# A two-layer encoder on one core: the hi and lo split of each weight chunk, in one piece or in two halves

## The chip, the cores and the metric

One core of one Trainium2 chip runs the whole program in one launch. The metric is device time in microseconds (us). The kernel before took 1776.52 us (median of 3 runs, 1774.86 to 1776.69).

## The reference

The reference runs two encoder layers over 256 positions of width 1024, in f32. Layer 0 mixes with two attentions side by side (grouped-query and latent), then applies a dense SwiGLU; layer 1 mixes with dilated attention, then sends each position to 2 of 8 SwiGLU experts. Both end with a gated embedding. Most of the bytes are the experts' weights: three matrices of 1024 x 3584 for each of eight experts.

```python
for i in range(DEPTH):
    a = rms_norm(h, mix_pre_g[i])
    m = mixer_gqa_mla(a, ...) if i % 2 == 0 else mixer_dilated(a, ...)
    h = h + rms_norm(m, mix_post_g[i])
    a = rms_norm(h, ffn_pre_g[i])
    f = swiglu(a, ...) if i % 2 == 0 else moe_swiglu(a, ...)   # experts: top 2 of 8
    h = h + rms_norm(f, ffn_post_g[i])
    gate = jax.nn.sigmoid(rms_norm(h, ple_gate_norm_g[i]) @ ple_w_gate[i])
    e = (p[i] @ ple_w_proj[i]) * gate
    h = h + rms_norm(e, ple_post_g[i])
```

## The kernel before

Every large product is taken with three matmuls in a reduced f32 format (`mm3`, L1391): each operand is split into a rounded part, hi, and what is left, lo, and the three products hi x lo, hi x hi and lo x hi are summed in PSUM (L1394 to L1396).

All weights pass through one stream of *chunks*, in one fixed order that is set when the program is written (`chunks`, L340 to L374). A chunk is 128 partitions by up to 2048 columns: one, two or four k-tiles (row blocks of 128 of the weight matrix) side by side. A k-tile is 1184 wide in the first eight chunks, 768 and 1024 in the next two, 1024 in a chunk of two tiles, and 512 in a chunk of four. Four engines handle chunk n:

- SP issues its load into one of 5 slots of `raw` (`load`, L376). From the sixth chunk on it waits until chunk n-5 has been split.
- ScalarE (ACT) copies `raw` to `whi`, which rounds it (`chunk_hi`, L385), when the load has landed and TensorE has done with chunk n-4, whose place in `whi` it takes (there are 4).
- VectorE (DVE) writes `wlo` = `raw` - `whi` (`chunk_lo`, L394), when the copy is done.
- TensorE (PE) waits for that (`chunk`, L402), multiplies, and counts the chunk as used on its last matmul.

```python
act.activation(whi[:, n % SPLIT, 0:w], raw[:, n % RAW, 0:w], ACT.Copy).then_inc(whi_ok, 1)
dve.tensor_tensor(wlo[:, n % SPLIT, 0:w], raw[:, n % RAW, 0:w], whi[:, n % SPLIT, 0:w].bitcast(F32),
                  ALU.subtract).then_inc(split_ok, 1)
pe.wait_ge(split_ok, n + 1)
```

ACT and DVE run their instructions in the order in which they are written, and do much else beside the split: norms, softmax, SiLU, the copies out of PSUM. Where the split of a chunk stands among this is written by hand: in the attention of layer 0 at steps 11 and 14 (`SPLIT_AT`, `heads_T` at L768 and L1135), in the feed-forward stages three chunks ahead of PE (`LEAD`).

An expert is 42 chunks: for each of seven blocks of 512 hidden columns two chunks of gate weights, two of up weights (four k-tiles each) and two of down weights (two k-tiles each), gate and up of a block ahead of down of the block before. An expert with at most 128 positions runs the *plain* code (`expert` at L842, L1284 and L1699), 12 matmuls of 512 columns for a chunk, with the positions as the stationary side. One with more runs the *full* code (`full_expert` at L875, L1315 and L1741), with both position blocks. Both stand in the program for each expert, and ACT and DVE branch over the one that isn't taken (L907 to L910, L1354 to L1357). In this run seven experts are plain and the fourth is full.

In a plain expert DVE also multiplies SiLU(gate) by up (L1299) and splits the transposed hidden block (`hidden_lo`, L1269), both behind the split of a later chunk; PE waits for that hidden split before the down chunks of the block.

Behind the last expert the rows of all experts are gathered, weighed and added (`weigh` at L837, `combine` at L1279), the embedding is transposed and split (`embedding_lo`, L1020), and layer 1 ends.

## Time and profile before

| | |
|---|---|
| median of 3 runs | 1776.52 us |
| the profiled execution | 1772.77 us, its span on the core 1770.5 us |
| PE busy | 1684.2 us (95% of the span) |
| DVE busy | 1225.3 us (69%) |
| ACT busy | 1044.4 us (59%) |
| chain that ended last | PE 88%, DVE 6%, ACT 3%, DMA 2% |
| split of the chunks, DVE L399 | 422 instructions, 955.2 us |
| split of the chunks, ACT L392 | 422 instructions, 798.9 us |

The profiled execution lies 3.75 us below the median, and 2.27 us of it lie outside the span. The chain that ended last is followed back from the last instruction of the program; the time that a line has there, and not its busy time, is what the program waited for it. A row of the timeline begins with its start and its duration in us; in brackets stands how long the engine had been idle, and what ended that.

### The profile page before, as it was taken

The page shows a single profiled execution, that of the slowest core. Times are in us where ns is not written, and L with a number is a line of the kernel's source. Part 1 is how long each engine was busy: PE and PEld are TensorE (multiplying, and loading weights), DVE is VectorE, ACT ScalarE, POOL GpSimd, SP SyncE. Part 2 cuts the span into 40 slices and gives each one's busy share as a digit, 9 for nine tenths or more (in the row PEclk, how much of TensorE's full clock was granted, in tenths as well). Part 3 has the DMA queues.
Part 4 walks back from the last instruction along what each step waited for, and adds up shares of the span by engine and source line. Part 5 has one row for each costly group of instructions (what it writes and reads, how often), then busy time and mean ns, then how long its engine had stood idle before and what let it go on. Part 6 is the DMA issues. An engine that isn't in the chain of part 4 may idle for free.

```text
span 1770.5 us, 21476 instructions
## 1 busy us (share of the span) xinstructions
PE 1684.2 (95%) x8903; PEld 1429.8 (81%) x8903; DVE 1225.3 (69%) x989; ACT 1044.4 (59%) x930; POOL 36.8 (2%) x48
## 2 busy tenths in 40 slices
PE   6889999998999799999999999999999999999986
PEld 6658999986887678878888999998888888887865
DVE  4746545455655488888888644445888888888884
ACT  4636443345444367777777544434777777776763
POOL 0200000000000010000000000000000000002000
PEclk9989999998999899999999999999999999999998
DMA  7624555552661189999999855556999999999960
GB/s 271 258 78 179 187 176 185 191 190 95 214 200 50 47 322 381 356 379 382 362 393 379 288 190 190 181 182 221 356 371 364 393 363 378 382 356 391 394 254 25
DMA packets 190484, 467.16 MB, mean 264 GB/s; under 512 B 7566, under 2 KB 7616, under 8 KB 190368
## 3 DMA queue, kind: packets, MB, share of 16 engines
q1 hardware_dynamic: 183472, 440.62, 69.3%
q0 software_dynamic: 5680, 20.75, 3.1%
q10 hardware_dynamic: 1216, 4.21, 0.6%
q8 instruction: 77, 1.26, 0.3%
q14 instruction: 39, 0.32, 0.0%
HBM read 449.82 MB, written 15.73 MB: 263 GB/s over the span
## 4 chain that ended last, share of the span: by engine, by line
PE 88%; DVE 6%; ACT 3%; DMA 2%; issue 1%; POOL 0%; ACTq 0%; DVEq 0%; POOLq 0%
PE ps L1394 27%; PE ps L1396 27%; PE ps L1395 27%; PE ps L1374 4%; DVE wlo L399 2%; PE ps L1696 1%; ACT whi L392 1%; PE ps L1455 1%; DVE xn L965 1%; DVE h L967 1%; DMA raw<-in_moe_w_gate 1%; DMA raw<-in_moe_w_down 1%; DVE xTl L933 1%; DVE arena L952 0%; ACT arena L608 0%
## 5 line engine op out<-in xcount | busy, mean ns | idle before, releaser
L399 DVE TENSOR_TENSOR wlo<-raw,whi 128x2048 fp32r<-128x2048 f32 (+1 forms) x422 | 955.2, 2269 | 396.9 <-ACT whi L392 395.6
L392 ACT ACTIVATE whi<-raw 128x2048 fp32r<-128x2048 f32 (+1 forms) x422 | 798.9, 1898 | 398.6 <-PE ps L1396 368.0
L1394 PE MATMUL ps<-wlo,fr_arena 128*128 128x512 f32 (+1 forms) x1428 | 565.7, 396 | 13.3 <-DVE fr_arena L933 12.0
L1396 PE MATMUL ps<-whi,fr_arena 128*128 128x512 f32 (+1 forms) x1428 | 561.3, 393 | 0.0
L1395 PE MATMUL ps<-whi,fr_arena 128*128 128x512 f32 (+1 forms) x1428 | 558.4, 391 | 0.0
L1394 PEld LDWEIGHTS ps<-wlo,fr_arena 128*128 128x128 f32 x1428 | 269.2, 189 | 71.2 <-DVE wlo L399 6.1
L1396 PEld LDWEIGHTS ps<-whi,fr_arena 128*128 128x128 f32 x1428 | 269.1, 188 | 58.7
L1395 PEld LDWEIGHTS ps<-whi,fr_arena 128*128 128x128 f32 x1428 | 269.4, 189 | 57.0
L1394 PE MATMUL ps<-xTl,whi 128*128 128x256 f32 x896 | 254.6, 284 | 3.4 <-DVE xTl L933 3.3
L1396 PE MATMUL ps<-xTh,wlo 128*128 128x256 f32 x896 | 254.4, 284 | 0.0
L1395 PE MATMUL ps<-xTh,whi 128*128 128x256 f32 x896 | 254.3, 284 | 0.0
L1394 PEld LDWEIGHTS ps<-xTl,whi 128*128 128x128 f32 x896 | 170.5, 190 | 4.5 <-DVE xTl L933 3.5
L1395 PEld LDWEIGHTS ps<-xTh,whi 128*128 128x128 f32 x896 | 170.6, 190 | 0.4
L1396 PEld LDWEIGHTS ps<-xTh,wlo 128*128 128x128 f32 x896 | 170.6, 190 | 0.0
L1394 PE MATMUL ps<-wlo,xTh 128*128 128x512 f32 (+2 forms) x304 | 119.6, 393 | 10.6 <-DVE xTl L933 5.4
L1396 PE MATMUL ps<-whi,xTl 128*128 128x512 f32 (+2 forms) x304 | 118.4, 389 | 0.0
L1395 PE MATMUL ps<-whi,xTh 128*128 128x512 f32 (+2 forms) x304 | 118.2, 389 | 0.0
L1394 PEld LDWEIGHTS ps<-wlo,xTh 128*128 128x128 f32 x304 | 58.7, 193 | 23.4 <-DVE wlo L399 5.5
L608 ACT ACTIVATE fr_arena<-arena 128x512 fp32r<-128x512 f32 (+1 forms) x46 | 28.5, 629 | 72.0 <-DVE arena L1042 55.0
L1396 PEld LDWEIGHTS ps<-whi,xTl 128*128 128x128 f32 x304 | 58.5, 193 | 11.4
L1395 PEld LDWEIGHTS ps<-whi,xTh 128*128 128x128 f32 x304 | 58.7, 193 | 10.9
L852 ACT ACTIVATE arena<-ps 128x512 f32<-128x512 f32 x49 | 29.3, 599 | 34.7 <-PE ps L1396 34.6
(193 smaller groups left out, 875.4 us busy)
## 6 DMA issues: line engine op xcount, KB each, us to landing
raw<-in_moe_w_gate SPq DMA_DIRECT2D x112, 1024.0 KB, 6.8
raw<-in_moe_w_up SPq DMA_DIRECT2D x112, 1024.0 KB, 7.3
raw<-in_moe_w_down SPq DMA_DIRECT2D x112, 1024.0 KB, 6.8
raw<-in_dil_w_qkv SPq DMA_DIRECT2D x18, 1024.0 KB, 5.1
raw<-in_ffn_w_gate SPq DMA_DIRECT2D x14, 1024.0 KB, 5.1
raw<-in_ffn_w_up SPq DMA_DIRECT2D x14, 1024.0 KB, 5.1
raw<-in_ffn_w_down SPq DMA_DIRECT2D x14, 1024.0 KB, 4.9
raw<-in_ple_w_gate SPq DMA_DIRECT2D x8, 1024.0 KB, 5.8
```

Of the source, the lines that this page charges most:

```text
L392: act.activation(whi[:, n % SPLIT, 0:w], raw[:, n % RAW, 0:w], ACT.Copy).then_inc(whi_ok, 1)
L399: dve.tensor_tensor(wlo[:, n % SPLIT, 0:w], raw[:, n % RAW, 0:w], whi[:, n % SPLIT, 0:w].bitcast(F32), ALU.subtract).then_inc(split_ok, 1)
L608: return act.activation(out, in_, ACT.Copy, scale=scale)
L852: act.activation(msg, bank(0), ACT.Silu).then_inc(moe_silu, 1)
L933: dve.tensor_tensor(out, whole, hi.bitcast(F32), ALU.subtract).then_inc(ok, 1)
L965: link(dve.tensor_tensor(xn[:, t, :], y(t), gb[:, g, :], ALU.mult))
L967: dve.scalar_tensor_tensor(out=h[:, t, :], in0=xn[:, t, :], scalar=prstd[:, t:t + 1], in1=h[:, t, :], op0=ALU.mult, op1=ALU.add).then_inc( ...
L1374: return pe.matmul(out_, lhsT, rhs, start=start, stop=stop)
L1394: pe.matmul(out_, lh, rl, start=start, stop=False, skip_group_check=True)
L1395: pe.matmul(out_, lh, rh, start=False, stop=False, skip_group_check=True)
L1396: return pe.matmul(out_, ll, rh, start=False, stop=stop, skip_group_check=True)
L1455: q = pe.transpose(ps[:, T_BANK[u % 2], to * P:(to + 1) * P], probs(u)[:, a * P:(a + 1) * P], ident)
```

## The change

The hi copy and the lo subtraction of a chunk become two instructions each, on the first and the second half of its columns, so 422 of each become 844. `whi_ok` and `split_ok` now count halves. DVE's first half waits only for ACT's first half. PE waits at the chunk's start for its first half, and for the second (`second_half`) ahead of the first matmul that reads the upper half of the k-tiles; for a chunk of one k-tile, where the halves are halves of the columns, it waits for both at the start, as before. SP's load waits, as before, until both halves of chunk n-5 are split. Loads, slots and matmuls, and the order of the chunks, stay as they are.

```diff
--- before.py
+++ after.py
@@ -375,12 +375,13 @@
 
         def load(eng, n, source, tiles, width):
             if n >= RAW:
-                eng.wait_ge(split_ok, n - RAW + 1)
+                eng.wait_ge(split_ok, 2 * (n - RAW + 1))
             dst = raw[:, n % RAW, 0:tiles * width].rearrange("p (k n) -> p k n", k=tiles)
             eng.dma_start(dst, source).then_inc(slot_in[n % RAW], 16)
 
-        def width_of(n):
-            return chunks[n][1] * chunks[n][2]
+        def halves_of(n):
+            w = chunks[n][1] * chunks[n][2]
+            return slice(0, w // 2), slice(w // 2, w)
 
         def chunk_hi(act, n):
             if n >= len(chunks):
@@ -388,20 +389,25 @@
             act.wait_ge(slot_in[n % RAW], 16 * (n // RAW + 1))
             if n >= SPLIT:
                 act.wait_ge(chunk_used, n - SPLIT + 1)
-            w = width_of(n)
-            act.activation(whi[:, n % SPLIT, 0:w], raw[:, n % RAW, 0:w], ACT.Copy).then_inc(whi_ok, 1)
+            for cols in halves_of(n):
+                act.activation(whi[:, n % SPLIT, cols], raw[:, n % RAW, cols], ACT.Copy).then_inc(whi_ok, 1)
 
         def chunk_lo(dve, n):
             if n >= len(chunks):
                 return
-            dve.wait_ge(whi_ok, n + 1)
-            w = width_of(n)
-            dve.tensor_tensor(wlo[:, n % SPLIT, 0:w], raw[:, n % RAW, 0:w], whi[:, n % SPLIT, 0:w].bitcast(F32),
-                              ALU.subtract).then_inc(split_ok, 1)
+            for i, cols in enumerate(halves_of(n)):
+                dve.wait_ge(whi_ok, 2 * n + i + 1)
+                dve.tensor_tensor(wlo[:, n % SPLIT, cols], raw[:, n % RAW, cols], whi[:, n % SPLIT, cols].bitcast(F32),
+                                  ALU.subtract).then_inc(split_ok, 1)
 
         def chunk(pe, n, tiles, width):
-            pe.wait_ge(split_ok, n + 1)
+            pe.wait_ge(split_ok, 2 * n + (2 if tiles == 1 else 1))
             return [w[:, n % SPLIT, 0:tiles * width].rearrange("p (k n) -> p k n", k=tiles) for w in (whi, wlo)]
+
+        def second_half(pe, n, tiles, k, first):
+
+            if first and tiles > 1 and k == tiles // 2:
+                pe.wait_ge(split_ok, 2 * n + 2)
 
         def expert_chunk(e):
             return C_MOE + N_FFN * e
@@ -1409,6 +1415,7 @@
                 for t in range(T):
                     for j, (a, b) in enumerate(banks):
                         for k in range(tiles):
+                            second_half(pe, n, tiles, k, t == j == 0)
                             q = mm3(ps[:, starts[t] + j, 0:b - a], lhs(k, t), at(w, k, slice(a, b)),
                                     first and k == 0, last and k == tiles - 1)
                     if done is not None and t == 0:
@@ -1496,6 +1503,7 @@
                 for t in range(T):
                     for j, (a, b) in enumerate(HALVES):
                         for k in range(PK):
+                            second_half(pe, n0, PK, k, t == j == 0)
                             q = mm3(ps[:, 2 * t + j, :], at((pTh, pTl), k, slice(t * P, (t + 1) * P)),
                                     at(w, k, slice(a, b)), k == 0, k == PK - 1)
                     if l == 0 and t == 0:
@@ -1510,6 +1518,7 @@
                             normalised(3 * l + 2, t, 4)
                         for j, (a, b) in enumerate(HALVES):
                             for k in range(2):
+                                second_half(pe, n0 + 1 + i, 2, k, t == j == 0)
                                 q = mm3(ps[:, 4 + 2 * t + j, :], at(xT, 2 * i + k, slice(t * P, (t + 1) * P)),
                                         at(w, k, slice(a, b)), i == 0 and k == 0, i == 3 and k == 1)
                         if i == 3 and (l or t == 0):
@@ -1532,6 +1541,7 @@
                 w = chunk(pe, n, 4, FC)
                 for f in range(FT):
                     for k in range(4):
+                        second_half(pe, n, 4, k, f == 0)
                         q = mm3(ps[:, (0 if kind == "g" else 2) + f // 2, (f % 2) * SEQ:(f % 2 + 1) * SEQ],
                                 at(w, k, slice(f * P, (f + 1) * P)), at(xT, 4 * half + k),
                                 half == 0 and k == 0 and f % 2 == 0, half == 1 and k == 3)
@@ -1625,6 +1635,7 @@
                         if c >= 2 and half == 0:
                             pe.wait_ge(dil_rows_ok, 2 * c - 3 + t)
                         for k in range(4):
+                            second_half(pe, n, 4, k, t == 0)
                             q = mm3(ps[:, 2 * (c % 2) + t, :], at(xT, 4 * half + k, slice(t * P, (t + 1) * P)),
                                     at(w, k, slice(0, FC)), half == 0 and k == 0, half == 1 and k == 3)
                         if t == 0 and half:
@@ -1715,6 +1726,7 @@
                             at_least(pe, moe_y_ok, 2 * e)
                         for j2, (a, b) in enumerate(HALVES):
                             for k in range(2):
+                                second_half(pe, n, 2, k, j2 == 0)
                                 q = mm3(ps[:, 4 + j2, :], at((mhTh, mhTl), c % 2, slice((2 * half + k) * P, (2 * half + k + 1) * P)),
                                         at(w, k, slice(a, b)), c == 0 and half == 0 and k == 0,
                                         c == NFC - 1 and half == 1 and k == 1)
@@ -1729,6 +1741,7 @@
                         if half == 0:
                             at_least(pe, moe_silu if kind == "g" else moe_hidden, e * NFC + c)
                         for k in range(4):
+                            second_half(pe, n, 4, k, True)
                             q = mm3(bank(0 if kind == "g" else 1), at((xgh, xgl), 4 * half + k), at(w, k, slice(0, FC)),
                                     half == 0 and k == 0, half == 1 and k == 3)
                     q.then_inc(chunk_used, 1)
```

On **ACT**, where the plain code of the first expert begins (the first row is the branch on the number of positions), before:

```order
L907 COMPARE_AND_BRANCH
L392 ACTIVATE whi<-raw 128x2048 [waits chunk_used,slot_in0]
L852 ACTIVATE arena<-ps 128x512 [waits chunk_used]
L392 ACTIVATE whi<-raw 128x2048 [waits chunk_used,slot_in1]
L392 ACTIVATE whi<-raw 128x2048 [waits chunk_used,slot_in2]
L392 ACTIVATE whi<-raw 128x2048 [waits chunk_used,slot_in3]
L392 ACTIVATE whi<-raw 128x2048 [waits chunk_used,slot_in4]
```

and now:

```order
L913 COMPARE_AND_BRANCH
L393 ACTIVATE whi<-raw 128x1024 [waits chunk_used,slot_in0]
L393 ACTIVATE whi<-raw 128x1024
L858 ACTIVATE arena<-ps 128x512 [waits chunk_used]
L393 ACTIVATE whi<-raw 128x1024 [waits chunk_used,slot_in1]
L393 ACTIVATE whi<-raw 128x1024
L393 ACTIVATE whi<-raw 128x1024 [waits chunk_used,slot_in2]
L393 ACTIVATE whi<-raw 128x1024
L393 ACTIVATE whi<-raw 128x1024 [waits chunk_used,slot_in3]
L393 ACTIVATE whi<-raw 128x1024
L393 ACTIVATE whi<-raw 128x1024 [waits chunk_used,slot_in4]
L393 ACTIVATE whi<-raw 128x1024
```

The waits for the load and for PE stand on the first half alone, and the second follows it directly. Between two chunks everything else (L852, now L858) keeps its place.

On **DVE**, in the same place, the subtractions, the product SiLU x up (L1299, now L1305) and the split of the hidden block (L933, now L939), before:

```order
L1354 COMPARE_AND_BRANCH
L399 TENSOR_TENSOR wlo<-raw,whi 128x2048 [waits whi_ok] x3
L1299 TENSOR_TENSOR arena<-arena,ps 128x512 [waits chunk_used,moe_silu]
L399 TENSOR_TENSOR wlo<-raw,whi 128x2048 [waits whi_ok] x3
L933 TENSOR_TENSOR fr_arena<-ps,fr_arena 128x512 [waits moe_hidden_hi]
L399 TENSOR_TENSOR wlo<-raw,whi 128x2048 [waits whi_ok]
```

and now:

```order
L1360 COMPARE_AND_BRANCH
L400 TENSOR_TENSOR wlo<-raw,whi 128x1024 [waits whi_ok] x6
L1305 TENSOR_TENSOR arena<-arena,ps 128x512 [waits chunk_used,moe_silu]
L400 TENSOR_TENSOR wlo<-raw,whi 128x1024 [waits whi_ok] x6
L939 TENSOR_TENSOR fr_arena<-ps,fr_arena 128x512 [waits moe_hidden_hi]
L400 TENSOR_TENSOR wlo<-raw,whi 128x1024 [waits whi_ok] x2
```

Each subtraction has become two that each wait for ACT, and the two other instructions stand behind twice as many as before.

On **PE**, the first gate chunk of the second block in the first plain expert (12 matmuls, of which the first eight are shown), before:

```order
L1394 MATMUL ps<-wlo,fr_arena 128x512 [waits moe_silu,split_ok]
L1395 MATMUL ps<-whi,fr_arena 128x512
L1396 MATMUL ps<-whi,fr_arena 128x512
L1394 MATMUL ps<-wlo,fr_arena 128x512
L1395 MATMUL ps<-whi,fr_arena 128x512
L1396 MATMUL ps<-whi,fr_arena 128x512
L1394 MATMUL ps<-wlo,fr_arena 128x512
L1395 MATMUL ps<-whi,fr_arena 128x512
```

and now:

```order
L1400 MATMUL ps<-wlo,fr_arena 128x512 [waits moe_silu,split_ok]
L1401 MATMUL ps<-whi,fr_arena 128x512
L1402 MATMUL ps<-whi,fr_arena 128x512
L1400 MATMUL ps<-wlo,fr_arena 128x512
L1401 MATMUL ps<-whi,fr_arena 128x512
L1402 MATMUL ps<-whi,fr_arena 128x512
L1400 MATMUL ps<-wlo,fr_arena 128x512 [waits split_ok]
L1401 MATMUL ps<-whi,fr_arena 128x512
```

The seventh matmul, the first that reads the third k-tile, carries a wait of its own; no instruction is added on PE.

## Rows read from the trace of the kernel before

**Rows 1.** The page's chain that ended last: shares of the span by engine, then by line.

```profile
PE 88%; DVE 6%; ACT 3%; DMA 2%; issue 1%; POOL 0%; ACTq 0%; DVEq 0%; POOLq 0%
PE ps L1394 27%; PE ps L1396 27%; PE ps L1395 27%; PE ps L1374 4%; DVE wlo L399 2%; PE ps L1696 1%; ACT whi L392 1%; PE ps L1455 1%; DVE xn L965 1%; DVE h L967 1%; DMA raw<-in_moe_w_gate 1%; DMA raw<-in_moe_w_down 1%; DVE xTl L933 1%; DVE arena L952 0%; ACT arena L608 0%
```

**Rows 2.** Who waited for DVE's subtraction L399: us in total, times.

```profile
  PE ps L1394: 5.7, 2
```

**Rows 3.** Busy time and instructions by engine, granted clock, DMA, inside a plain expert.

```profile
800.00:850.00 50.00, 50.00 (x226) 41.17 (x225) 43.77 (x24) 37.24 (x24) 0.00 (x0) 1.00 1.03 382
```

**Rows 4.** Timeline of ACT, one block (six chunks) of a plain expert.

```profile
800.20 0.60 ACT L852 ACTIVATE arena<-ps 128x512 f32<-128x512 f32 x1 [0.77 <-PE ps L1396]
...
806.20 1.92 ACT L392 ACTIVATE whi<-raw 128x2048 fp32r<-128x2048 f32 x1 [0.83 <-PE ps L1396]
...
817.13 0.60 ACT L852 ACTIVATE arena<-ps 128x512 f32<-128x512 f32 x1 [0.77 <-PE ps L1396]
```

**Rows 5.** The split by shape: count, busy us, mean ns, idle us before it.

```profile
L392 ACT ACTIVATE whi<-raw 128x2048 fp32r<-128x2048 f32 x412 | 787.2, 1915 | 384.5 <-PE ps L1396 353.9 <-issue 8.7 <-DMA raw<-in_moe_w_up 8.3
...
L392 ACT ACTIVATE whi<-raw 128x1024 fp32r<-128x1024 f32 x1 | 1.1, 1061 | 1.7 <-PE ps L1396 1.7
...
L399 DVE TENSOR_TENSOR wlo<-raw,whi 128x2048 fp32r<-128x2048 f32 x412 | 941.3, 2290 | 385.4 <-ACT whi L392 384.0 <-issue 0.6
...
L399 DVE TENSOR_TENSOR wlo<-raw,whi 128x1024 fp32r<-128x1024 f32 x1 | 1.2, 1225 | 1.0 <-ACT whi L392 1.0
```

**Rows 6.** Timeline of DVE and PE at the first chunk of the program.

```profile
15.95 5.30 DVE L399 TENSOR_TENSOR wlo<-raw,whi 128x1184 fp32r<-128x1184 f32 x4 [0.81 <-ACT whi L392]
...
17.40 0.80 PE L1394 MATMUL ps<-wlo,xTh 128*128 128x512 f32 x1 [5.08 <-DVE wlo L399]
```

**Rows 7.** Timeline of DVE and PE at the two splits inside the attention of layer 0.

```profile
95.13 2.29 DVE L399 TENSOR_TENSOR wlo<-raw,whi 128x2048 fp32r<-128x2048 f32 x1 [2.17 <-ACT whi L392]
...
99.33 1.11 PE L1455 MATMUL ps<-tab,arena 128*128 128x128 f32 x4 [1.02 <-DVE arena L1003]
...
108.17 2.29 DVE L399 TENSOR_TENSOR wlo<-raw,whi 128x2048 fp32r<-128x2048 f32 x1 [2.17 <-ACT whi L392]
...
112.03 1.11 PE L1455 MATMUL ps<-tab,arena 128*128 128x128 f32 x4 [2.28 <-DVE arena L1003]
```

**Rows 8.** Timeline of ACT, DVE and PE behind the first expert; last row: the third.

```profile
755.36 1.92 ACT L392 ACTIVATE whi<-raw 128x2048 fp32r<-128x2048 f32 x1 [3.96 <-issue]
...
757.66 7.32 ACT L392 ACTIVATE whi<-raw 128x2048 fp32r<-128x2048 f32 x4
...
759.66 0.50 PE L1394 MATMUL ps<-wlo,fr_arena 128*128 128x512 f32 x1 [0.66 <-DVE wlo L399]
...
764.60 6.69 DVE L399 TENSOR_TENSOR wlo<-raw,whi 128x2048 fp32r<-128x2048 f32 x3
...
771.21 0.69 DVE L933 TENSOR_TENSOR fr_arena<-ps,fr_arena 128x512 fp32r<-128x512 f32 x1
...
772.00 0.47 PE L1394 MATMUL ps<-wlo,fr_arena 128*128 128x512 f32 x1 [0.60 <-issue]
...
996.97 1.91 ACT L392 ACTIVATE whi<-raw 128x2048 fp32r<-128x2048 f32 x1 [4.77 <-issue]
```

**Rows 9.** Timeline of DVE and PE in the last expert, behind the gather of rows.

```profile
1631.54 2.29 DVE L399 TENSOR_TENSOR wlo<-raw,whi 128x2048 fp32r<-128x2048 f32 x1 [0.28 <-ACT whi L392]
...
1634.58 0.47 PE L1394 MATMUL ps<-wlo,fr_arena 128*128 128x512 f32 x1 [2.65 <-DVE fr_arena L933]
```

**Rows 10.** Timeline of ACT, DVE and PE behind the last expert.

```profile
1714.27 2.17 ACT L608 ACTIVATE arena<-arena,rs 128x1024 f32<-128x1024 f32 x2
...
1720.03 2.29 DVE L399 TENSOR_TENSOR wlo<-raw,whi 128x2048 fp32r<-128x2048 f32 x1
...
1722.97 0.50 PE L1394 MATMUL ps<-wlo,fr_arena 128*128 128x512 f32 x1 [2.24 <-DVE fr_arena L933]
```

**Rows 11.** The page's smaller queue of instruction loads: packets, MB, share.

```profile
q14 instruction: 39, 0.32, 0.0%
```

## The prediction

> **What bounds the kernel now.** I read the chain of waits first. PE holds 88% of it; DVE's subtraction has 2% and ACT's hi copy 1% [rows 1], by these rounded shares some 53 us of the 1770.5 us span. That is the ceiling: only where a split lies on the chain can its form matter. Who waited for the subtraction says how little of it PE meets directly: 5.7 us in two places [rows 2]. The reader is to see in the stretch inside a plain expert that PE is busy for all of its 50 us, at a granted clock of 1.00 (the level of 2.4 GHz), with DVE busy for 43.77 us and ACT for 37.24 us beside it, and the DMA engines at a share of 1.03 [rows 3]. There ACT idles 0.83 us before a hi copy until PE has used an older chunk, and a block of six chunks takes 817.13 - 800.20 = 16.93 us, 2.82 us a chunk [rows 4]. So the split runs ahead and is held back by PE. Halves cannot make this stretch faster; they can make it slower only if DVE runs out of room. What can be won lies where the split has lost its lead.
>
> **What an instruction more costs.** A lone hi copy of 2048 columns takes 1915 ns and one of 1024 takes 1061; the subtractions take 2290 and 1225 [rows 5]. Two halves, each at a lone one's price, cost 207 ns more on ACT and 160 ns more on DVE: the upper bounds. Copies in a row cost less: four took 7.32 us, so each after the first took (7.32 - 1.92) / 3 = 1.80, 0.12 less than a lone one; three subtractions took 6.69, so 2.20 each after the first, 0.09 less [rows 8]. That gives the lower bounds, 0.09 us on ACT and 0.07 us on DVE for each chunk. I take these, since a second half follows its first directly, like the copies in those rows. Over 422 chunks that is 38 to 87 us of ACT and 30 to 68 us of DVE. Nearly all of it is hidden by PE: 50 us hold 17.7 chunks, so DVE's 43.77 us become 45.0 to 46.6 and ACT's 37.24 become 38.8 to 40.9, both below 50. If that cover goes, every microsecond counts (third rival).
>
> PE gets no instruction, only a wait on a matmul that exists. Met waits of the same kind stand at each chunk's start, and PE is busy for 50.00 of 50 us with them [rows 3], so I price a met one at nothing. Behind an unmet one the rest of the chunk is queued, but it waited longer before. SP's load waits for the same event as before, which comes earlier; the loads and their queue are otherwise as they were.
>
> **What a chunk without lead gains.** Before, hi and lo of a lone chunk took 1.92 + 0.03 + 2.29 = 4.24 us, as behind the first expert from 755.36 until PE starts at 759.66 [rows 8]. Now the first half is ready after 1.06 + 0.03 + 1.23 = 2.32 us (1.92 earlier), and both after 1.06 + 0.03 + (2.29 + 0.07) = 3.45 us (0.79 earlier). Place by place:
>
> - *Start.* PE waits 5.08 us for the first subtraction [rows 6]. This chunk is one k-tile, so PE needs both halves. What goes is half of the hi copy: 592 columns at (1915 - 1061) / 1024 = 0.83 ns, 0.49 us, less 0.07 on DVE: **-0.42 us**.
> - *Attention of layer 0.* DVE idles 2.17 us until ACT's hi copy is done, then subtracts for 2.29 us, with the maxima and the normalisation queued behind it; PE then waits 1.02 and 2.28 us for the latter [rows 7]. The subtraction ends 0.79 earlier; ACT's copy for PE, queued behind the hi, comes 0.09 later. **-0.70 us** twice.
> - *Behind the first expert.* ACT stands idle for 3.96 us that nothing in the profile explains but issue, and PE loses 0.66 us at 759.66 and 0.60 us at 772.00 [rows 8]. The first wait goes, as the first half is ready at 757.68. The second is for the hidden split at 771.21, behind six subtractions in a row; they begin 1.92 - 1.06 = 0.86 us earlier and take 6 x 0.07 = 0.42 longer. What is late next is thus still the hidden split: 1.26 us of waits become 0.82, **-0.44 us**.
> - *Last expert.* PE waits 2.65 us for the hidden split behind the subtraction of a chunk that has just landed, at 1631.54 [rows 9]: **-0.79 us**.
> - *Behind the last expert.* ACT's weighing at 1714.27 is queued behind the last expert's last hi copy, and DVE's embedding split behind two more subtractions with combines between them; PE waits 2.24 us for it at 1722.97 [rows 10]. These copies have long landed, so here the instruction more is paid: 0.09 + 2 x 0.07, **+0.23 us**.
>
> The sum is -0.42 - 1.40 - 0.44 - 0.79 + 0.23 = **-2.82 us**. The profiled execution (1772.77 us) would become 1769.95; the median lies 3.75 us above it, so I forecast **1773.7 us**, 0.16% less. A measurement of this kernel can tell about 0.2%, 3.55 us, from no change.
>
> **Code that grows.** Counted in the built program, ACT's plain code of an expert grows from 121 to 163 instructions and its full code from 139 to 181; DVE's from 72 to 114 and from 93 to 135. Behind each plain expert both engines branch over the full code. ACT stood idle on issue behind the first expert (3.96 us) and the third (4.77 us) [rows 8], and behind no other. I read these as code that was not there yet; the branch over it gets longer. The smaller instruction queue moved 0.32 MB in 39 packets, 8.2 KB each [rows 11]. The Trainium skill (Runtime: NRT & Kernel Launch, section Instruction fetch mechanics) says that an engine holds two blocks of 16 KiB, 256 instructions each, and that a taken branch whose target lies outside them waits for a fetch. By that rule a branch over 139 or 181 instructions reaches the next block at most, and the time would be the sum above; by the packets a block is half as large, the longer branch overshoots more often, and the first rival decides.
>
> **The rivals.**
>
> 1. *More stops for code give the gain back.* Three more come behind other experts, on ACT or DVE. A stop costs the 0.82 us that is left of the two waits behind the first expert. 3 x 0.82 = 2.5, so 1776.2 us. For it: the branch over ACT's full code already stops it, and DVE's new one (135) is about as long as ACT's old one. Against it: only two stops in the run, with none on DVE. Six stops give 1778.6; slower by over 0.2% needs eight at this price, or six at the old 1.26.
> 2. *The loads gain too.* In the last expert the chain runs through two loads, 1% of the span each [rows 1], which SP issues when a subtraction ends. If both came 0.79 earlier, and the stop behind the first expert vanished (0.82), the sum would be -2.82 - 1.58 - 0.82 = -5.2 us: 1771.3 us. Against it: DMA is saturated there (1.03 in the like stretch [rows 3]), so a load issued earlier would only queue longer.
> 3. *DVE becomes the bound of the plain experts*, slower than before. A block costs DVE 6 x 2.29 + 0.69 for the hidden split [rows 5, 8] and, I estimate, as much for the product of the same shape: 15.1 of 16.93 us [rows 4]. The room is 1.8 us, 0.30 us a chunk. From there on each 0.1 us costs 0.1 x 42 x 7 = 29 us. A pair that is 0.40 us dearer would give some 1803 us. Against it: the rows allow at most 0.16.
> 4. *The halves do nothing*: the split is far enough ahead everywhere but at the start, and the places above are held by something else that is late next: 1776 us.
>
> **How the numbers follow.** Forecast 0.42, rival 1 0.27, rival 2 0.18, rival 3 0.06, rival 4 0.07. Faster by over 0.2% are rival 2 and a small part of the forecast, if its places give 30% more than I took: 0.24. Slower are rival 3 and the tail of rival 1: 0.12. Within 0.2%: 0.64. The range reaches from rival 2 to six stops of rival 1, 1771.0 to 1779.0 us; the dearer bounds of the instruction more (0.21 on ACT, 0.16 on DVE) move the sum by 1.2 us at most (six subtractions at 0.09, the attention and the tail) and lie inside it. Left out is about 0.15.
>
> **What would show it.** Hi and lo at 844 instructions each, lone halves near 1.06 and 1.23 us, DVE's busy time up by 30 to 68 us. PE's matmuls inside a plain expert at the same pace, 16.93 us a block, with no idle time at the new wait. PE's first wait near 4.7 us instead of 5.08; its waits for the normalisation near 0.3 and 1.6 instead of 1.02 and 2.28; 1.9 instead of 2.65 in the last expert. Idle time of ACT or DVE on issue behind more experts speaks for rival 1; blocks longer than 16.93 us, with DVE busy throughout, for rival 3. The forecast is wrong if the median moves by more than 0.2% either way.

## The result

The changed kernel takes 1770.55 us (median of 20 runs, 1765.97 to 1775.90) for 1774.93 of the kernel before (20 runs): a ratio of 0.9972, 95% interval 0.9964 to 0.9981. It is 0.28% faster, more than the forecast of 0.16% and 0.45 us under the low end of the range. Two later comparisons gave 0.9978 [0.9965, 0.9991] and 0.9985 [0.9969, 1.0001]. Its profiled execution took 1772.35 us, 0.42 less than that of before; the two profiles alone show almost nothing of the gain, so further profiles of both kernels follow below.

Changed kernel, from the page: the smaller instruction queue, and the chain's shares.

```profile
q14 instruction: 51, 0.42, 0.1%
...
PE 90%; DVE 5%; ACT 2%; issue 1%; DMA 1%; POOL 0%; ACTq 0%; DVEq 0%; POOLq 0%
```

Its split by shape (count, busy us, mean ns, idle us before it), and who waited for the subtraction, now L400.

```profile
L400 DVE TENSOR_TENSOR wlo<-raw,whi 128x1024 fp32r<-128x1024 f32 x824 | 968.2, 1220 | 334.9 <-ACT whi L393 333.6
L393 ACT ACTIVATE whi<-raw 128x1024 fp32r<-128x1024 f32 x824 | 824.5, 1052 | 365.1 <-PE ps L1402 346.3 <-issue 7.8 <-DMA raw<-in_moe_w_down 3.8
```

```profile
  PE ps L1400: 8.5, 4
```

A half costs 1052 and 1220 ns on average, near the 1061 and 1225 that [rows 5] gave for 1024 columns. TensorE still meets the subtraction directly only a few times, now 8.5 us in four places for 5.7 in two [rows 2], and 12 more packets of code are loaded [rows 11].

Changed kernel, timelines of PE, ACT and DVE at the places of the sum.

```profile
17.18 0.80 PE L1400 MATMUL ps<-wlo,xTh 128*128 128x512 f32 x1 [4.65 <-DVE wlo L400]
...
99.76 1.97 PE L1380 MATMUL ps<-xn,arena 128*64 128x256 f32 x4 [1.75 <-ACT xn L614]
...
112.96 0.33 PE L1462 MATMUL ps<-tab,arena 128*128 128x128 f32 x1 [1.41 <-DVE arena L1009]
...
756.98 1.06 ACT L393 ACTIVATE whi<-raw 128x1024 fp32r<-128x1024 f32 x1 [3.75 <-issue]
...
773.19 0.47 PE L1400 MATMUL ps<-wlo,fr_arena 128*128 128x512 f32 x1 [0.74 <-DVE wlo L400]
...
1724.29 0.71 PE L1400 MATMUL ps<-wlo,fr_arena 128*128 128x512 f32 x1 [2.38 <-DVE fr_arena L939]
```

The start waits 4.65 us for 5.08 [rows 6]; the 2.28 before the normalisation is 1.41 and the 1.02 is gone [rows 7]; one wait of 0.74 stands for 0.66 and 0.60 behind the first expert [rows 8]; the wait at the tail is 0.14 longer [rows 10]. These lie near the forecast. The last expert's wait of 2.65 us [rows 9], forecast at 1.9, can't be compared here: it is gone, because TensorE is held up ahead of it (1.85 us at 1617.70, below). And four ends of experts that were quiet before are not any more.

Changed kernel, end of the second, fifth, sixth and seventh expert: ACT (three rows), DVE (two), and the wait of PE that follows the last.

```profile
876.21 2.01 ACT L393 ACTIVATE whi<-raw 128x1024 fp32r<-128x1024 f32 x2 [2.59 <-PE ps L1402]
...
1357.16 2.01 ACT L393 ACTIVATE whi<-raw 128x1024 fp32r<-128x1024 f32 x2 [2.98 <-PE ps L1402]
...
1471.81 3.90 ACT L393 ACTIVATE whi<-raw 128x1024 fp32r<-128x1024 f32 x4 [0.54 <-ACT xn L614]
...
1480.19 1.23 DVE L400 TENSOR_TENSOR wlo<-raw,whi 128x1024 fp32r<-128x1024 f32 x1 [4.93 <-ACT whi L393]
...
1602.12 1.22 DVE L400 TENSOR_TENSOR wlo<-raw,whi 128x1024 fp32r<-128x1024 f32 x1 [5.08 <-ACT whi L393]
...
1617.70 0.47 PE L1400 MATMUL ps<-wlo,fr_arena 128*128 128x512 f32 x1 [1.85 <-DVE wlo L400]
```

ACT's four halves were done at 1471.81 + 3.90 = 1475.71, yet DVE goes on at 1480.19: the releaser named had long been done, and DVE stood still for at least 4.48 us. Behind the stop at 1602.12 TensorE runs dry some 14 us later. At the second end ACT comes to this copy 16.0 us behind the expert's last transposes, and 13.3 us behind them in the kernel before, which does not stop there; so the row names PE, but most of the 2.59 us is a stop as well. These are the stops of the first rival.

**The table that the experiments are read by.** From the fourth group of hidden transposes (L1696 of before) in one plain expert to the fourth in the next is a step; the fourth expert is the full one, so 3-5 spans it. "Head" runs from the start to the first such mark, "end" from the last one to the last expert's last transposes, "tail" from there on. Times in us, from each profile.

| profile | head | 1-2 | 2-3 | 3-5 | 5-6 | 6-7 | 7-8 | end | tail |
|---|---|---|---|---|---|---|---|---|---|
| before | 695.5 | 121.44 | 119.65 | 363.27 | 119.65 | 119.68 | 123.40 | 42.23 | 65.7 |
| b2_before_again | 695.9 | 121.38 | 119.68 | 363.69 | 119.64 | 119.66 | 124.26 | 42.26 | 65.6 |
| changed | 697.7 | 120.42 | 119.42 | 361.17 | 119.60 | 121.82 | 124.25 | 41.52 | 64.2 |
| a2_after_again | 690.3 | 120.24 | 119.96 | 361.16 | 121.38 | 121.94 | 123.15 | 41.53 | 64.2 |
| a3_after_again | 690.5 | 119.45 | 121.34 | 361.17 | 121.25 | 121.44 | 121.91 | 41.53 | 65.8 |
| e1_experts | 694.8 | 119.39 | 119.42 | 362.81 | 119.46 | 121.38 | 122.68 | 41.51 | 66.1 |
| e2_outside | 695.2 | 119.89 | 120.11 | 364.42 | 119.75 | 121.43 | 124.27 | 42.32 | 67.1 |
| e3_pe_both | 697.7 | 119.84 | 121.62 | 362.80 | 119.70 | 121.50 | 122.17 | 41.54 | 65.8 |
| e4_quarters | 691.5 | 120.04 | 122.16 | 363.05 | 122.34 | 122.21 | 123.02 | 41.38 | 66.7 |
| h_first | 694.1 | 120.27 | 119.73 | 363.93 | 121.66 | 121.28 | 123.87 | 42.32 | 65.9 |
| h_attn | 690.9 | 120.14 | 120.10 | 365.11 | 119.73 | 121.50 | 124.09 | 42.32 | 64.0 |
| s_before_straight | 696.5 | 119.66 | 119.67 | 361.72 | 119.64 | 119.67 | 125.15 | 42.26 | 65.8 |
| s_before_again | 696.1 | 119.64 | 119.65 | 361.82 | 119.66 | 119.68 | 125.18 | 42.25 | 65.9 |
| s_after_straight | 696.9 | 119.47 | 119.46 | 361.20 | 119.41 | 119.46 | 121.08 | 41.52 | 65.9 |
| s_after_again | 695.1 | 119.46 | 119.46 | 363.12 | 119.45 | 119.45 | 120.46 | 41.53 | 64.2 |
| s_experts_straight | 697.0 | 119.39 | 119.42 | 362.79 | 119.41 | 119.46 | 120.72 | 41.53 | 64.1 |
| s_pe_both_straight | 697.6 | 119.45 | 119.46 | 362.78 | 119.39 | 119.41 | 121.78 | 41.53 | 65.9 |
| s_last_straight | 696.7 | 119.74 | 119.75 | 362.30 | 119.75 | 119.75 | 121.91 | 41.53 | 65.7 |
| s_last_again | 697.3 | 119.73 | 119.97 | 362.57 | 119.96 | 119.76 | 122.49 | 41.54 | 64.1 |
| s_not_last | 696.8 | 119.38 | 119.42 | 364.15 | 119.42 | 119.46 | 125.94 | 42.33 | 65.8 |

Read down: an undisturbed plain step is 119.65 us in whole chunks (119.74 in kernels that have halves elsewhere) and 119.45 in halves; ahead of 7-8, whatever is 1 us or more above that has a stop ahead of it; the end is 42.25 or 41.53; the head of one and the same kernel differs by 7 us.

### The profile page after: what moved, and what is told of

Same layout as the page of the kernel before. It is cut to its first block, busy times and chain, and to the rows that moved or that the text cites. A ratio compares the mean times of both kernels' runs of the same rounds, so it can differ in the third digit from the quotient of the medians.

```text
span 1770.1 us, 22320 instructions
## 1 busy us (share of the span) xinstructions
PE 1688.7 (95%) x8903; PEld 1435.3 (81%) x8903; DVE 1252.7 (71%) x1411; ACT 1082.0 (61%) x1352; POOL 31.8 (2%) x48
## 4 chain that ended last, share of the span: by engine, by line
PE 90%; DVE 5%; ACT 2%; issue 1%; DMA 1%; POOL 0%; ACTq 0%; DVEq 0%; POOLq 0%
PE ps L1400 28%; PE ps L1402 27%; PE ps L1401 27%; PE ps L1380 4%; DVE wlo L400 2%; PE ps L1707 1%; PE ps L1462 1%; DVE xn L971 1%; DVE h L973 1%; DMA raw<-in_moe_w_down 1%; ACT whi L393 1%; PE ps L1394 0%; DVE xTl L939 0%; DVE arena L958 0%; ACT arena L624 0%
## 5 line engine op out<-in xcount | busy, mean ns | idle before, releaser
L400 DVE TENSOR_TENSOR wlo<-raw,whi 128x1024 fp32r<-128x1024 f32 (+1 forms) x844 | 982.7, 1210 | 344.5 <-ACT whi L393 343.1
L393 ACT ACTIVATE whi<-raw 128x1024 fp32r<-128x1024 f32 (+1 forms) x844 | 837.1, 1043 | 377.4 <-PE ps L1402 358.5
L858 ACT ACTIVATE arena<-ps 128x512 f32<-128x512 f32 x49 | 29.2, 596 | 30.2 <-PE ps L1402 27.9
```

The costliest lines, as they stand in the source:

```text
L393: act.activation(whi[:, n % SPLIT, cols], raw[:, n % RAW, cols], ACT.Copy).then_inc(whi_ok, 1)
L400: dve.tensor_tensor(wlo[:, n % SPLIT, cols], raw[:, n % RAW, cols], whi[:, n % SPLIT, cols].bitcast(F32), ALU.subtract).then_inc(split_ok, 1)
L858: act.activation(msg, bank(0), ACT.Silu).then_inc(moe_silu, 1)
```

## The experiments

### Which part of the change

**e1_experts**, **e2_outside**: halves in the experts only, or everywhere else only. A whole chunk adds 2 to each count. The line of e1_experts:

```diff
+        def halved(n):
+            return C_MOE <= n < C_PLE1
```

> Halves for the experts' 336 chunks alone, whole chunks elsewhere. The change gained 0.28% (about 5.0 us). Theory A, my sum mended by the ends of experts: the gain is a list of places where the split is late, and in the experts these are the end of the first expert (0.4), the last expert (0.8) and 0.16 us at each of the seven ends of plain experts, where PE waits for the product behind a subtraction (1.1): 2.3 us, ratio 0.9987, with the start and the attention as before. Rival L, the loads: SP issues each load 0.8 us earlier, which is worth most where DMA runs near its limit, in the plain experts; all of the gain is here, ratio 0.9972. Rival C, the clock: the gain is a change in how long PE runs at its lower granted clock and belongs to no place; the ratio is anything between 0.997 and 1.001, and the mean clock of its runs tells which.

Measured: 1770.57, ratio 0.9978 [0.9969, 0.9986], eleven runs within 4.6 us.

> The complement: halves for the 86 chunks outside the experts, whole chunks in them. Theory A: start -0.4, attention -1.3 to -1.4, tail +0.2 or less, so -1.5 us, ratio 0.9991; the ends of the seven plain experts take as long as before (8.38 us from the transposes of the last block but one to those of the last). Rival L: nothing outside is worth more than the 1.5 us of A, and the rest of the 5 us is missing. Rival C: between 0.997 and 1.001.

Measured: 1774.35, 0.9996 [0.9982, 1.0010], runs from 1766.67 to 1780.44. By medians the gain is the experts'; halves outside them scatter the runs. The first of the two reaches the changed kernel's median with whole chunks in the head: its steps 1-2 and 2-3 are undisturbed, and its steps and end sum to 1006.6 us.

**e3_pe_both**: ACT and DVE in halves, TensorE waiting for both at a chunk's start.

```diff
-            pe.wait_ge(split_ok, 2 * n + (2 if tiles == 1 else 1))
+            pe.wait_ge(split_ok, 2 * n + 2)
```

> Halves on ACT and DVE as in the change, but PE waits for both at a chunk's start, as before the change. Theory A: every place but the end of the first expert needs only that the second subtraction ends 0.8 us earlier, so 0.9974 to 0.9976 (0.4 to 0.7 us less gain than the change). Rival L says the same, since the loads are unchanged. Rival P: what counts is that PE starts 1.9 us earlier on a chunk that has just landed, at every place where DMA is late in a run; then half of the gain or more goes, ratio 0.9986.

Measured: 1773.99, 0.9992 [0.9981, 1.0003]. It looked as if TensorE's early start on a first half were the gain. That reading falls below, with the stops out of the way: here the steps 2-3, 6-7 and 7-8 hold some.

**e4_quarters**: four pieces a chunk; TensorE waits for two, then for four.

> Four pieces for each chunk on ACT and DVE; PE still waits at the start for the first two and at the middle for all four. Theory A: a lone chunk is split a further 0.43 - 0.14 = 0.3 us earlier than in two halves, but each chunk costs DVE 0.14 us more and ACT 0.2 us more, 0.2 to 0.3 us more than whole chunks on DVE, which is the room of 0.30 us a chunk in the plain experts: blocks of 16.93 to 17.2 us, and the time between that of the change and that of before, 0.998 to 1.002. Rival D (DVE is the bound as soon as the room is gone): blocks longer than 17.3 us, 1.005 or more. Rival L: loads a further 0.3 us earlier, 0.996.

Measured: 1777.91, 1.0023 [1.0013, 1.0032]. Four of its steps are 2.7 us or more above 119.45, and 73 code packets are loaded for 51. Blocks inside an expert stay at 16.92 to 16.95 us, so rival D falls: DVE is not the bound. More pieces cost more than they bring, at the experts' ends.

### Do the stops belong to the kernel or to the run, and what makes them

Second profiles of both kernels, and both with another order of ACT's and DVE's code: each engine's full arms stand behind the rest of its program, as TensorE's do, so that plain experts follow each other without a taken jump over 139 or 93 instructions (181 or 135 in halves).

```diff
-                with act.If(many[e] < 1):
-                    expert(e)
-                with act.If(many[e] > 0):
-                    full_expert(e)
+                act.br_cond(many[e] > 0, f"act_full{e}", f"act_plain{e}")
+                nc.switch_bb(f"act_plain{e}", parent=above)
+                expert(e)
...
+            for e in range(NE):
+                nc.switch_bb(f"act_full{e}", parent=choices[e])
+                full_expert(e)
+                act.br(f"act_choice{e + 1}")
```

> The kernel before, unchanged, for a second profile of it. The profiles so far show ACT and DVE standing still for 4 to 5 us at some experts' ends (before: ACT 3.96 us from 751.4 and 4.77 us from 992.2, 'issue'), and TensorE starving some 12 to 25 us later: from the middle of one plain expert to the middle of the next, an undisturbed step takes 119.65 us in whole chunks, the ones behind a stop 121.4 to 124.3. Theory S, layout: where code lies decides which ends stop, so this profile stops behind the first and third expert again and nowhere else, with steps of 121.4, 119.65, (full expert), 119.65, 119.7, 123.4. Theory T, timing: the stops come and go by run; other ends show them, and the steps of this profile sum to some 2 us more than in the first one, as the median of 1774.6 lies 2 us above the first profiled run. Theory C, clock: the stages outside the experts differ, the steps don't.

Measured: 1774.93, 0.9998 [0.9989, 1.0007]; the same ends stop, and the plain steps ahead of 7-8 agree within 0.06 us. Theory S holds for before.

> The changed kernel, unchanged, for a second profile of it. Its first profiled run (1772.35) lay near the slow end of its 20 runs, with steps of 120.4, 119.4, (full), 119.6, 121.8, 124.25 from middle to middle of the experts. Theory S, layout: stops at the ends of the first, third, sixth and seventh expert again, and the same steps. Theory T, timing: fewer of them here, the undisturbed step of 119.4 (0.25 us under that of whole chunks) more often, and a time near the median of 1770.6. Theory C, clock: same steps, and what is won stands in the stages outside the experts, at a higher mean granted clock than 0.977.

Measured: 1769.88, 0.9978 [0.9965, 0.9991]. The profiled run took 1766.14. Its steps are no shorter than in the first profile; steps 5-6 and 6-7 are both disturbed here. Yet the same plain ends stop in all three profiles of the changed kernel: ACT's at the first, second and fifth expert, DVE's at the sixth and seventh. What differs is how long: ACT stands at the second end for 2.59, 3.29 and 4.66 us, and the step behind it takes 119.42, 119.96 and 121.34. So theory S holds here too, for the places; the length of a stop, and with it what it costs, changes from run to run. What differs by 7.4 us is the head, and with it the clock (below).

> The kernel before, whole chunks, with ACT's and DVE's code of the experts laid out as TensorE's is: the arms for a full expert stand behind everything else, so that plain experts follow each other without a jump over the other arm. Theory J, jumps: the stops of 4 to 5 us come from fetching code behind that jump; here no end of a plain expert shows ACT or DVE idle on 'issue' for over 2 us (only in front of and behind the full expert), every step takes 119.65 us, and the time falls by the 1.8 + 3.75 us that the first profile's disturbed steps held over that, to about 1769 to 1771. Rival D, the transfers: the stops come from the store of the rows, the gathers and the chunk loads that meet at an expert's end; the same stops stand, 1774.6.

Measured: 1771.45, 0.9983 [0.9974, 0.9991], and every plain step but the last is 119.64 to 119.67. Theory J holds: without the jump no plain end stops, in this and in the eight other profiles of such kernels; ACT's idle time on issue is left at the full expert (4.36 us ahead of it). Packets of the smaller instruction queue from 745 to 760 us, around the first end, in before and in s_before_again:

```profile
q14 instruction: 3, 0.02, 0.4%
```

```profile
q14 instruction: 1, 0.01, 0.1%
```

The step into the last expert stayed long, though, at 125.15, so the gain is 3 us and not 5.5.

> The changed kernel, chunks in halves, with ACT's and DVE's experts laid out the same way, the full arms last. If what the halves give is that they shorten what a stop costs, there is nothing left for them here: as s_before_straight within 1 us. If the halves save 0.25 us in each undisturbed step (119.4 for 119.65, six steps) and some 0.8 us at the last expert's end, as the first profiles showed, this kernel is 2 to 2.5 us under s_before_straight, at about 1767 to 1768.5. If the extra instructions bind somewhere, it is above it.

Measured: 1766.61, 0.9955 [0.9942, 0.9967] (5 runs). It is 4.8 us under s_before_straight, twice what I expected. The two profiles lie 5.7 us apart: the step into the last expert and its end give (125.15 - 121.08) + (42.26 - 41.52) = 4.8, the steps ahead of it 1.4, and head and tail take 0.5 back.

> s_before_straight unchanged, for a second profile. Expected again: plain steps of 119.66, no stop between plain experts, a step into the last expert of 123.5 to 125.2 with a wait of 2.6 to 2.8 us on the hidden split in it, an end of 42.26; the 1.7 us that the low granted clock cost behind that wait may be missing. Median 1771 to 1772.

Measured: 1772.08, 0.9984 [0.9976, 0.9993]; a wait of 2.73 us, a step of 125.18, and what the low clock costs is there again.

> s_after_straight unchanged, for a second profile and more runs (it had 5). Expected again: plain steps of 119.45, a step into the last expert of 120.7 to 121.8 with a wait of 0.6 to 1.8 us on the hidden split, an end of 41.52. Median 1765 to 1767; if the two groups of the changed kernel are there as well, some runs near 1762.

Measured: 1767.52, 0.9960 [0.9947, 0.9973], a pair on one chip: 4.6 us apart. No run came near 1762; the lowest is 1764.47. The step into the last expert differs by 125.18 - 120.46 = 4.7 us. Three views say why.

s_before_again, then s_after_again: DMA behind the seventh expert (last three columns: granted clock, DMA share, GB/s).

```profile
1576.00:1582.00 6.00, 6.00 (x33) 1.00 1.03 368
1582.00:1588.00 6.00, 6.00 (x28) 1.00 0.59 215
1588.00:1594.00 6.00, 6.00 (x28) 1.00 0.94 288
```

```profile
1574.00:1580.00 6.00, 6.00 (x34) 1.00 1.02 372
1580.00:1586.00 6.00, 6.00 (x28) 1.00 0.85 317
1586.00:1592.00 6.00, 6.00 (x28) 1.00 0.99 331
```

At this end the DMA engines run short of requests: SP issues a load when a subtraction has freed a raw buffer, and the splits queue there behind the copies of the rows. Counted from the seventh expert's last transposes (1578.8 and 1578.1), the subtraction of the last expert's first chunk ends at 8.14 us in whole chunks and at 6.93 in halves, and the load that it releases is issued right behind it: in whole chunks 0.7 us after the load before it has landed, in halves while that one is still on its way. The share rises from 0.59 to 0.85. Six microseconds at 0.26 more, and six at 0.05 more, are 1.9 us of transfer. After that both kernels run at 1.04, so this head start lasts. In the first pair the share rises less at this place (0.57 to 0.66, 6 to 12 us behind the transposes), with the load issued 1.2 us earlier there too.

s_before_again, then s_after_again: ACT, DVE and PE around the hidden split of the last expert's second block.

```profile
1616.11 1.92 ACT L392 ACTIVATE whi<-raw 128x2048 fp32r<-128x2048 f32 x1 [1.77 <-DMA raw<-in_moe_w_gate]
...
1627.14 1.92 ACT L392 ACTIVATE whi<-raw 128x2048 fp32r<-128x2048 f32 x1 [0.16 <-DMA raw<-in_moe_w_down]
...
1629.09 2.29 DVE L399 TENSOR_TENSOR wlo<-raw,whi 128x2048 fp32r<-128x2048 f32 x1 [0.27 <-ACT whi L392]
1631.30 0.68 DVE L947 TENSOR_TENSOR fr_arena<-ps,fr_arena 128x512 fp32r<-128x512 f32 x1
...
1632.13 0.77 PE L1422 MATMUL ps<-wlo,fr_arena 128*128 128x512 f32 x1 [2.73 <-DVE fr_arena L947]
```

```profile
1613.76 2.01 ACT L393 ACTIVATE whi<-raw 128x1024 fp32r<-128x1024 f32 x2 [0.71 <-DMA raw<-in_moe_w_gate]
...
1624.24 2.01 ACT L393 ACTIVATE whi<-raw 128x1024 fp32r<-128x1024 f32 x2
...
1625.34 2.36 DVE L400 TENSOR_TENSOR wlo<-raw,whi 128x1024 fp32r<-128x1024 f32 x2 [0.22 <-ACT whi L393]
1627.62 0.69 DVE L953 TENSOR_TENSOR fr_arena<-ps,fr_arena 128x512 fp32r<-128x512 f32 x1
...
1628.45 0.47 PE L1428 MATMUL ps<-wlo,fr_arena 128*128 128x512 f32 x1 [0.53 <-DVE fr_arena L953]
```

Counted from the same transposes, the gate chunk at the top (the second of the third block) has landed after 37.3 us in whole chunks and after 35.7 in halves, and the down chunk below it after 48.3 and 46.1. The hidden split (L947, L953) stands behind the subtraction of this down chunk, which ACT copies as soon as it has landed. It lands 2.2 us earlier, and its subtraction ends another 0.8 us earlier because it starts 1.1 us after the landing instead of 2.0. So TensorE goes on 3.0 us earlier and waits 0.53 us for 2.73. In the first pair the chunk lands 1.5 us earlier, and TensorE goes on 2.3 us earlier (a wait of 1.19 for 2.74). The loads thus weigh more than the subtraction; no run separates the two.

The same two kernels, PE and its clock behind that wait.

```profile
1632.00:1636.00 4.00, 3.87 (x10) 0.57 1.06 391
```

```profile
1628.00:1632.00 4.00, 3.55 (x16) 1.00 1.05 386
```

Behind the 2.73 us wait the granted clock fell to its lower level (1.2 GHz) for most of 4 us: (1 - 0.57) x 4 = 1.7 us more, in both profiles of the straight kernel in whole chunks. Behind 0.53 us it did not. Of the 4.7 us the wait is 2.2, the clock 1.7; the rest lies ahead of that wait.

The length of the wait alone does not decide on the clock. In before it is 2.65 us [rows 9], and behind it stands:

```profile
1634.00:1638.00 4.00, 3.42 (x15) 1.00 1.05 387
```

In before's second profile it is 2.70 us, and the clock stays at 1.00 too. So the 1.7 us belong to the comparison without the jump, and no run shows that halves win them from before.

### Which halves are needed

**s_experts_straight**, **s_last_straight**, **s_not_last**: no jump, halves in the experts, in the last one, in the first seven. The line of s_last_straight:

```diff
+            return C_MOE + N_FFN * (NE - 1) <= n < C_PLE1
```

> Halves only for the chunks of the experts, whole chunks elsewhere, and the plain experts' code without the jump. By the steps of s_before_straight and s_after_straight the halves are worth 0.2 us in each of four plain steps, 0.5 in the one over the full expert, 4.1 in the step into the last expert (125.15 to 121.08) and 0.74 at its end, all of it inside the experts: some 4.8 to 5.5 us under s_before_straight, so 1766 to 1767, as s_after_straight. If the outside halves carried a share, this is 1 us or more above s_after_straight.

Measured: 1765.46, 0.9953 [0.9940, 0.9966]. The outside halves bring nothing here. This version, whole chunks outside the experts and no jump, is 0.47% faster than before.

> Halves only for the 24 chunks of the last expert, whole chunks elsewhere, no jump between plain experts. Theory Z: nearly all of it lies in the last expert, where the loads are only just in time: its step falls from 125.15 to about 121.1 and its end from 42.26 to 41.5, the other steps stay at 119.65; about 4 us under s_before_straight, 1767 to 1768. Rival: the last step needs the 0.2 us that each expert before it gave, or chunks split ahead in the one before; then it stays at 123 or more and the time at 1769 or more.

Measured: 1770.65, 0.9982 [0.9974, 0.9991] (an expert has 42 chunks, not 24, and all of them are in halves).

> s_last_straight unchanged, for a second profile and more runs. If the last expert alone carries the gain: its step at 121 to 122 and its end at 41.5 again, and a median of 1768 to 1769 beside 1774.7 for the kernel before. If not: a step of 123.5 or more into the last expert, or lost time in the steps ahead of it, and a median near 1771 again.

Measured: 1771.45, 0.9983 [0.9975, 0.9992]. The profiles show the step at 121.9 and 122.5 and the end at 41.5, as theory Z has it; the median shows 0.7 us where they promise 1.8 to 3.1.

> Halves for the chunks of the first seven experts, whole ones in the last expert and outside, no jump between plain experts. Theory Z, the last expert: by the profile its step stays near 125 and its end at 42.3, the four plain steps fall from 119.66 to 119.45: about 1 to 1.5 us under s_before_straight, 1770 to 1770.5. Theory Y, the seven experts: halves there bring what s_experts_straight had over s_last_straight, 4 to 5 us under s_before_straight, 1766.5 to 1767.5, and the step into the last expert, whose first chunks are split by then, falls with them.

Measured: 1772.06, 0.9981 [0.9972, 0.9990], as whole chunks. The plain steps fall to 119.4, but 3-5 is 2.4 us longer, and the step into the last expert stays at 125.9. Theory Y falls. The two parts, 0.7 and 0.0 us, don't add up to the 4.6 to 6.0 of both; in these mixed kernels an undisturbed step in whole chunks is 119.74, 0.08 longer than in before (the last two groups of hidden transposes stand 8.45 us apart for 8.38), which explains a part only. By the medians, then, it is not shown that the last expert alone carries the gain.

**s_pe_both_straight**: e3's edit without the jump.

> Halves on ACT and DVE everywhere, but TensorE waits for both halves at a chunk's start, as e3_pe_both; without the jump. Theory A, shorter pieces on DVE: what the halves give is that small work (the hidden split, the transposed rows) no longer stands behind a whole 2.29 us piece and the chunk is ready 0.79 us earlier; TensorE's early start is worth nothing: steps of 119.45 and 121.1, end 41.5, time as s_after_straight. Theory P, TensorE's early start on a chunk that has just landed: the step into the last expert stays at 123 or more and the time at 1769 or more.

Measured: 1765.64, 0.9948 [0.9933, 0.9963]. Theory P falls: TensorE's early start is worth nothing that can be measured. What is left is theory A's shorter pieces on ACT and DVE, and the earlier loads that come with them.

### The clock of the head

**h_first**: only chunk 0 in halves. **h_attn**: the chunks ahead of layer 0's feed-forward. The line of h_first:

```diff
+            return n == 0
```

> The layout of before; only the first chunk is in halves, everything else whole. Its first wait is 0.43 us shorter and the rest as before, so by work alone 1774.2, within 0.03% of before. Theory C, clock: runs of the changed kernel fall into two groups, near 1766 and near 1774 to 1776, and the profiled one of the first group reached TensorE's 150 us mark 4 us earlier because the low granted clock fell on 10 to 30 us, where TensorE waits anyway, and not on 60 to 80; if the earlier start is what brings that group about, some of these runs lie 5 us or more under the others, down to 1767 to 1769; before shows hardly any such run. If none do, the start is not what brings it about.

Measured: 1776.36, 1.0011 [1.0002, 1.0020], no run under 1773. One split instruction more on each engine, and DVE now stops at the fifth, sixth and seventh end, while ACT's stop at the first is gone:

```profile
1359.94 2.29 DVE L408 TENSOR_TENSOR wlo<-raw,whi 128x2048 fp32r<-128x2048 f32 x1 [3.42 <-issue]
...
1481.44 2.29 DVE L408 TENSOR_TENSOR wlo<-raw,whi 128x2048 fp32r<-128x2048 f32 x1 [3.59 <-issue]
...
1602.70 2.29 DVE L408 TENSOR_TENSOR wlo<-raw,whi 128x2048 fp32r<-128x2048 f32 x1 [3.60 <-issue]
```

> The layout of before; halves for the chunks ahead of the feed-forward of layer 0 only (the first projections and the attention), whole ones elsewhere. If these chunks are what lets runs of the changed kernel fall into the faster group, 3 to 5 of 12 runs lie 6 to 9 us under the others, and a profile of such a run shows the low granted clock at 10 to 30 us in place of 60 to 80. If not, one group within 5 us. Its code moves too, so its stops behind the experts may differ from before by up to 4 us in all.

Measured: 1775.62, 0.9998 [0.9985, 1.0011], with runs at 1766.13, 1768.75 and 1770.27 under a group at 1772.6 to 1777.6: few, but the group seems to be there, and the profiled run (1770.27) has the head of the faster ones, 690.9. With e2_outside, 7 of 23 runs with halves ahead of the experts and none in them lie under 1771 us, for 7 of 159 of before.

> The changed kernel, unchanged, third profile. Expected: TensorE's fourth mark in the first expert near 697 us or near 690 us and nothing between, with the time near 1773 or 1767 accordingly; stops behind the sixth and seventh expert again (steps of 121.8 and 123 to 124.3); an end of 41.5. Median near 1770.

Measured: 1770.28, 0.9985 [0.9969, 1.0001]; the profiled run (1766.55) has the shorter head. Granted clock (third column from the right) in b2_before_again, in a3_after_again, and in the first profile of before:

```profile
10.00:30.00 20.00, 14.92 (x72) 1.00 0.79 284
60.00:80.00 20.00, 18.79 (x67) 0.66 0.59 233
...
120.00:160.00 40.00, 35.78 (x177) 0.96 0.37 126
```

```profile
10.00:30.00 20.00, 15.29 (x71) 0.83 0.77 279
60.00:80.00 20.00, 17.34 (x95) 1.00 0.61 244
...
120.00:160.00 40.00, 36.71 (x210) 1.00 0.41 142
```

```profile
10.00:30.00 20.00, 14.92 (x67) 0.83 0.75 278
60.00:80.00 20.00, 17.14 (x90) 1.00 0.65 256
80.00:120.00 40.00, 32.91 (x136) 0.83 0.16 53
120.00:160.00 40.00, 35.87 (x176) 0.96 0.36 126
```

In the shorter head the lower level falls on 10 to 30 us, right behind the wait for the first chunk and among other waits, and not on 60 to 80, where (1 - 0.66) x 20 = 6.8 us of TensorE's rate go. TensorE comes to its wait of 3.29 us behind the attention, ahead of the feed-forward, at 146.8 us for 151.0. But the place alone does not make the head short: the first profile of before has the lower level on 10 to 30 us as well and none on 60 to 80, loses (1 - 0.83) x 40 = 6.8 us from 80 to 120 instead, and has a head of 695.5. Of 44 runs of the changed kernel 18 lie under 1769 us, of 159 runs of before one (1768.93).

## Why the prediction was wrong

It forecast 1773.7 us and no measurable change. The median fell by 4.4 us, for 2.82 in its sum, and came out 0.45 us under the range. The step that failed is the price of the loads: it put them at nothing ("the loads and their queue are otherwise as they were"), and so took 0.79 us for the last expert, where TensorE goes on 2.3 to 3.0 us earlier once no stop covers the place. Besides, the sum held no term for the clock. In the kernel as it was changed, new stops take most of that back, and what made up its median is known only in part. That the forecast is no further off is partly luck: gains and stops that it left out cancel.

- **Price of an instruction more: right.** Two halves take 2.01 us on ACT and 2.36 on DVE, 0.09 and 0.07 more than whole chunks, the values I took. DVE's busy time rose by 27.4 us and ACT's by 37.6, just under the ranges. Blocks stay at 16.93 us.
- **Start, first expert, tail: right** in the first profile (4.65, one wait of 0.74, and 18.38 us from the last transposes at 1705.91 to 1724.29, 0.22 more). The wait of 0.74 is still for the hidden split, as I had it: that ends 0.10 us ahead of the matmul, though the row names the subtraction. It hangs on the length of the stop ahead of it, 3.75 us here; in the third profile ACT idles for 2.76 us there, and no wait is left.
- **Attention: about half shown.** The second profile of before lacks the wait of 1.02 us that I counted on; the transposes ahead of it run at the lower level there (1.97 us for 1.08), as in the changed kernel's first profile. Between like places of these two (99.18 to 120.89 and 99.76 to 120.73) 0.74 us are won, for 1.40 in the sum.
- **Last expert, -0.79 us: the term that was mis-sized.** Where no stop covers it, halves take 4.1 and 4.7 us off this step. I priced the earlier end of one subtraction, 0.8 us. Its wait sums two delays, the load (1.5 and 2.2 us) and the subtraction; the clock that fell behind the wait in whole chunks is another 1.7 us, which before itself does not lose.
- **"DMA is saturated there, so a load issued earlier would only queue longer": wrong.** I read 1.03 in the middle of an expert. At the end of the seventh the share is 0.59 for 6 us, and there an earlier free buffer is an earlier load. The second rival's mechanism is real, and its 1771.3 us the nearest figure; the stop that it let vanish did not go.
- **Rival 1 came as well**, with four more stops and at 0.82 us a stop priced too low: a stop costs a plain step nothing (2.59 us long, step 119.42) or up to 2.5 us (steps of 121.3 to 121.9 for 119.45). Ahead of 7-8, the changed kernel's profiles show two or three plain steps of 120.2 or more, before's one. That gives back most of what the last expert wins: from 1-2 to the end, before's two profiles sum to 1009.3 and 1010.6 us, the changed kernel's three to 1008.1 to 1009.4.
- **Code fetch.** Behind plain experts ACT or DVE stood still for 2.6 to 5.1 us, and no longer without the jump. By the Trainium skill (Runtime: NRT & Kernel Launch, section Instruction fetch mechanics), a taken branch out of the two blocks held waits for a fetch. The stops and their end agree with that. With its block of 256 instructions I had reckoned no new stops; they came. The queue whose packets grow with ACT's and DVE's code (39 in before, 51 in changed, 73 in quarters) moves 8.2 KB a packet, the other instruction queue 16.4 KB (77 packets in every run). For ACT and DVE blocks half that size fit better; no run tests it.
- **Missed: 0.2 us in each plain step.** The last two groups of hidden transposes are 8.22 us apart for 8.38. What ended that wait was not isolated.
- **Missed: the clock of the head.** In the means of the profiles, head 695.7 to 692.8, steps and end 1009.9 to 1008.6, tail 65.7 to 64.7 make 5.2 us of gain, and the head is over half of it. But two of the three profiles of the changed kernel are of runs under 1769 us, and only 18 of its 44 runs are, so these means give the head too much. Over all runs the mean granted clock is 0.9789 (44 runs) for 0.9778 (150 runs of before): (0.9789 - 0.9778) x 1770 = 1.9 us, my estimate of the clock's part in the whole program. The tail's two levels, 64 and 66 us, occur in kernels with whole chunks in the tail too (h_attn 64.0, before 65.7).

So without the jump the halves are worth 4.6 to 4.8 us by the medians. In the profiles of the two pairs, the steps and the end differ by 6.2 and 5.0 us; less 1.7 for the clock behind the wait, 4.5 and 3.3 us are work, most of it in the last expert. In the layout of before, new stops leave 1.4 us of that in the means, and the clock gives some 1.9 more. With halves in the experts alone, the same median comes from fewer stops than in the changed kernel, with whole chunks in the head. Open: what makes up the rest of the median, why the head is shorter in some runs and not in others (h_attn suggests the attention chunks), what makes the clock fall behind one wait and not behind another as long, why last expert and other experts alone fall short of both, and the 0.08 us of the mixed kernels.

## What to carry to other kernels

Price a transfer's earlier start where its buffer comes free, from the DMA share of that very stretch, not from the middle of the loop. Where an unrolled kernel jumps over a rarely taken arm, put that arm behind the program before tuning anything near it: here that was worth 0.17% alone and 0.40 to 0.45% with the halves, and until then one added instruction was enough to move stops of 4 us about. A gain of a few microseconds is to be read from several profiles, stage by stage, and with the granted clock beside it.
